# Context state sums of a state-space mixer as three products of rounded halves

## The chip, the cores and the metric

The kernel runs on one core of a Trainium2 chip. The metric is the device time of one launch in microseconds (us), as the median of several runs.

## What is computed

The program is a trunk of two layers over 256 latent and 256 context tokens of width 2048: a neighbourhood attention layer, then a bidirectional state-space mixer with 64 heads of 64 channels in 8 groups, and a final norm. The change acts in the second layer. There, for each direction, the context tokens are summed into a state of 64 x 128 for every head, which the latent tokens then read:

```python
xdt = xs * dt[..., None]                    # tokens weighted by their step
...
tail = jnp.exp(cs[:, -1:] - cs)[..., None]
state = (state * jnp.exp(cs[:, -1])[..., None, None]
         + jnp.einsum('bsgn,bsgkp->bgkpn', bc, xc * tail))
...
y = y + jnp.einsum('blgn,bgkpn->blgkp', cc, state) * jnp.exp(cs)[..., None]
```

The kernel folds dt and all decays into one factor for each context token and head, so that a state is one sum over the 256 context tokens.

## The kernel before

Nearly all of TensorE's time goes to projections. Each projection keeps its weights and activations as two rounded halves (a value rounded to the short float32 form, `fp32r`, and what is left of it), and makes three products: high by high, high by low, low by high (L373, L375, L377). ScalarE makes the high half of each weight tile (L353), VectorE the low half (L357). The second mixer walks over 8 groups of 4 pairs of heads. For each pair TensorE projects a 512-column tile, makes the states of the pair before (`states`), projects a 256-column tile, and makes the outputs of the pair before (`products`); the mixer's element-wise work runs beside it on the three other engines, in an order that is written out for each engine. The two state matmuls of a pair read plain float32 (`b_tok`, the weighted tokens `xdt`), while the products with the finished state read halves. A next 512-column tile starts when the products are issued and VectorE has made its low half.

Of the kernel before, what the change touches and what calls it, by code (L numbers as in the profile page):

```python
# [19 lines left out]
F32 = mybir.dt.float32  # L20
F32R = mybir.dt.float32r
ALU = mybir.AluOpType
# [3 lines left out]
P = 128  # L26
# [85 lines left out]
def trunk(nc, x, c, ctx, c_ctx, na_norm_w, na_ada_w, na_ada_b, na_w_in, na_rpb, na_w_out,  # L112
# [3 lines left out]
    with es:  # L116
# [20 lines left out]
        def region(kb, *dims, of=None):  # L137
            size = 1
            for d in dims:
                size *= d  # L140
            lo = int(kb * KB)
            assert lo + size <= 104 * KB
            v = (arena if of is None else of)[:, lo:lo + size]
            names = "abcd"[:len(dims)]
            if len(dims) > 1:
                v = v.rearrange("p (%s) -> p %s" % (" ".join(names), " ".join(names)),
                                **{n: d for n, d in zip(names[1:], dims[1:])})
            return v
# [21 lines left out]
        def y_place(act3, k):  # L170
# [60 lines left out]
        state_hi, state_lo = region(84.25, 2 * P, of=rounded), region(102.25, 2 * P, of=rounded)  # L231
        c_hi, c_lo = region(32, LAT, of=rounded), region(33, LAT, of=rounded)
        b_t = region(85.25, 2, LAT)
        b_tok = region(87.25, 2, P)
        c_t = region(88.25, LAT)
        cb_raw = region(89.25, 2, LAT)
        cb_m = region(91.25, 3 * LAT)
# [77 lines left out]
        s_zth = sem("ssd_z_tanh")  # L315
        s_x1, s_xdt, s_st, s_stev, s_y3 = (sem("x_tok_turned"), sem("xdt_ready"), sem("state_done"),
                                           sem("state_ready"), sem("y_products"))
        s_btr, s_btev, s_cb, s_cbev, s_cbm = (sem("b_turned"), sem("b_tok_ready"), sem("cb_done"),
                                              sem("cb_raw_ready"), sem("cb_masked"))
        s_csf, s_csh = [sem("cs_full0"), sem("cs_full1")], [sem("cs_half0"), sem("cs_half1")]  # L320
        s_dec, s_exp2, s_mix, s_e2, s_y = (sem("decay_arg"), sem("decay_ready"), sem("mix_ready"),
                                           sem("inter_decay"), sem("y_ready"))
# [238 lines left out]
        def _(pool):  # L561
# [161 lines left out]
            def make_mix(pair, turn):  # L723
# [4 lines left out]
                nc.gpsimd.tensor_tensor(flat, flat, w_cb.rearrange("p h s l -> p (h s l)"), ALU.mult)\  # L728
                  .then_inc(s_mix, 1)

            def add_square(pair, turn):
                pool.wait_ge(s_sqs, turn.at(pair + 1))
                pool.wait_ge(s_acs, turn.at(pair + 3))
                nc.gpsimd.tensor_tensor(acc[:, 0:LAT], acc[:, 0:LAT], sq_s, ALU.add).then_inc(s_acs, 1)

            def group_steps(g, first):
                t1, t4 = (Turn(), Turn()) if first else (Turn(g, 1), Turn(g, 4))
                if not first:
                    make_mix(-1, t4)
                    add_square(-2, t4)  # L740
                mask_cb(t1)
                if not first:
                    add_square(-1, t4)
                for j in range(PAIRS - 1):
                    make_mix(j, t4)
                    if j > 0:
                        add_square(j - 1, t4)

            group_steps(0, True)
            with pool.Fori(1, GROUPS) as i:  # L750
                group_steps(i, False)
            add_square(30, Turn())
            make_mix(31, Turn())
            add_square(31, Turn())
            pool.wait_ge(s_gb, 32)
# [9 lines left out]
        def _(act):  # L765
# [295 lines left out]
            def cb_by_dt(p, t1, t4):  # L1061
# [11 lines left out]
                                                    scale=dt)  # L1073
                last.then_inc(s_wdt, 1)

            def state_evac(p, t4):
                act.wait_ge(s_st, t4.at(p + 1))
                nc.scalar.activation(state_hi, bank[3][:, 0:2 * P], ACT.Copy).then_inc(s_stev, 1)
# [35 lines left out]
            def ssd_group(g, first, last=False):  # L1114
                t1, t4, t6, t10 = (Turn(),) * 4 if first else (Turn(g, 1), Turn(g, 4), Turn(g, 6), Turn(g, 10))
                if first:
                    hi_s(2, t10)
                    act.wait_ge(s_dtv, 1)
                    nc.scalar.activation(dt_e, dt_e, ACT.Exp).then_inc(s_dte, 1)
                    evac_conv(0, 0, t10, t6)  # L1120
                    act.wait_ge(s_dtu, 1)
                    nc.scalar.activation(dt_l, dt_u, ACT.Ln).then_inc(s_dtl, 1)
                    act.wait_ge(s_dtl, 1)
                    nc.scalar.activation(dt_r, dt_l, ACT.Exp, scale=-1.0).then_inc(s_dtl, 1)
                    act.wait_ge(s_raw[0], landed(N_SSD + 3, Turn()))
                    act.wait_ge(s_used, N_DT + 1)
                    nc.scalar.activation(w_hi[:, 0, :], raw[0], ACT.Copy).then_inc(s_hi, 1)
                else:
                    z_tanh_s(3, Turn(g, 10, -10))
                    hi_s(1, t10)  # L1130
                    decays(-1, t4)
                    square(-2, t4)
                    evac_conv(0, 0, t10, t6)
                    state_evac(-1, t4)
                    hi_s(2, t10)
                conv_tanh(0, t6)
                evac_conv(1, 1, t10, t6, 1)
                if not first:
                    hi_s(3, t10)
                conv_tanh(1, t6, 1)  # L1140
                if not first:
                    square(-1, t4)
                for j in range(PAIRS):
                    if last and j == PAIRS - 1:
                        last_pair(t1, t4, t6, t10)
                        return
                    evac_conv(2 + 2 * j, 2 + j, t10, t6)
                    if j > 0:
                        state_evac(j - 1, t4)
                    hi_s(4 + 2 * j, t10)  # L1150
                    if first and j == 0:
                        act.wait_ge(s_cs, 1)
                        act.dma_start(cs_scr, cs_row[:, 0:LAT]).then_inc(s_cst, 16)
                        nc.scalar.activation(dt_u[:, 0:CTX], cs_row[:, LAT:TOK], ACT.Exp, scale=-1.0,
                                             bias=dtb[:, 3:4]).then_inc(s_tail, 1)
                    if j == 0:
                        act.wait_ge(s_btr, t1.at(1))
                        nc.scalar.activation(b_tok.rearrange("p a b -> p (a b)"), bank[7][:, 0:2 * P], ACT.Copy)\
                          .then_inc(s_btev, 1)
                        act.wait_ge(s_conv, t6.at(2))  # L1160
                        nc.scalar.activation(c_hi, c_t, ACT.Copy).then_inc(s_chi, 1)
                    conv_tanh(2 + j, t6)
                    if j > 0:
                        cb_by_dt(j, t1, t4)
                    if j < PAIRS - 1:
                        z_tanh_s(j, t10)
                        hi_s(5 + 2 * j, t10)
                        if j == 0:
                            act.wait_ge(s_cb, t1.at(1))
                            if not first:  # L1170
                                act.wait_ge(s_cbm, t1.at(0))
                            nc.scalar.activation(cb_raw.rearrange("p a b -> p (a b)"), bank[6][:, :], ACT.Copy)\  # L1172
                              .then_inc(s_cbev, 1)
                        if j == 0:
                            cb_by_dt(0, t1, t4)
                        decays(j, t4)
                        if j > 0:
                            square(j - 1, t4)
# [26 lines left out]
            y_high(24, 28)  # L1205
            for i in range(6, 9):
                fin_hi(i)
            state_evac(-1, end)
            fin_hi(9)
            decays(-1, end)  # L1210
# [36 lines left out]
        def _(dve):  # L1247
# [546 lines left out]
            def ssd_group(g, first, last=False):  # L1794
# [31 lines left out]
                for j in range(PAIRS):  # L1826
# [14 lines left out]
                    if j < PAIRS - 1:  # L1841
                        z_gate_s(j, t10, t4)
                        if first and j == 0:
                            dve.wait_ge(s_ftr, 1)
                            nc.vector.tensor_copy(f_tok.rearrange("p a b -> p (a b)"), bank[4][:, :])\
                              .then_inc(s_fev, 1)
                            nc.vector.tensor_copy(cs_tok.rearrange("p a b -> p (a b)"), bank[5][:, 0:2 * P])\
                              .then_inc(s_fev, 1)
                            dve.wait_ge(s_fev, 2)
                            x_weighted(0, t4)  # L1850
                        lo_s(5 + 2 * j, t10)
                        if j == 0:
                            dve.wait_ge(s_chi, t1.at(1))
                            nc.vector.tensor_tensor(c_lo, c_t, c_hi.bitcast(F32), ALU.subtract)
                        if j > 0:
                            combine(j - 1, t4)
                        if not (first and j == 0):
                            x_weighted(j, t4)
                        decay_args(j, t4)
                        cb_diagonals(j, t4)  # L1860
# [90 lines left out]
        def _(pe):  # L1951
# [264 lines left out]

            def states(p, t4, group):

                pe.wait_ge(s_xdt, t4.at(p + 1))
                pe.wait_ge(s_btev, group)  # L2220
                for t in range(2):
                    mm = nc.tensor.matmul(bank[3][:, 0:2 * P], b_tok[:, t, :], xdt[:, :, t, :],  # L2222
                                          start=(t == 0), stop=(t == 1))
                mm.then_inc(s_st, 1)

            def products(p, t4):
# [161 lines left out]
```

## Time and profile before

| | value |
|---|---|
| time, median of 3 runs | 2078.53 us (2078.01 to 2082.38) |
| span of the profiled execution | 2075.9 us |
| TensorE (PE) busy | 2017.7 us, 97% |
| VectorE (DVE) busy | 1459.5 us, 70% |
| ScalarE (ACT) busy | 967.6 us, 47% |
| GpSimd (POOL) busy | 665.7 us, 32% |
| state matmuls L2222 | x128 records, 377 to 379 ns each |
| product of decays and weights, L728 POOL, 128x1024 | x32, mean 2392 ns |
| PE waits for the low half (L373 for L357), 1144 to 1945 us | 3.6 us in total, 7 times |

The profiled execution took about the time of the runs. PE is the engine that is nearly always busy. A plain float32 matmul appears as two records, so that the two state matmuls of a pair are four records. Records of matmuls overlap in time, so the cost of a row of them is read from their starts and not from the sum of their durations.

### The profile page before, as it was taken

The numbers are of one execution on the slowest core, as the hardware profiler recorded it, in microseconds if no ns is written. First come the engines' busy times: TensorE is split into PE (matmuls) and PEld (weight loads), VectorE is DVE, ScalarE is ACT, GpSimd is POOL, SyncE is SP. The second block draws the span as 40 slices with busy tenths as digits, with TensorE's granted clock in tenths as the row PEclk, the third lists the DMA queues.
The fourth block names the chain that finished last, engine by engine and source line by source line (L and its number), as shares of the span: only waits on it lengthen the run. The fifth ranks groups of instructions, "written<-read, shape, count | busy, mean of one in ns | idle before, by whom it ended". The sixth has DMA issues, their size and how long they took to land.

```text
span 2075.9 us, 31012 instructions
## 1 busy us (share of the span) xinstructions
PE 2017.7 (97%) x10458; PEld 1674.5 (81%) x10458; DVE 1459.5 (70%) x2076; ACT 967.6 (47%) x1398; POOL 665.7 (32%) x568
## 2 busy tenths in 40 slices
PE   5998999999999999999999999999999999999998
PEld 3567888888888888878878888888888888888886
DVE  5248777777777777774348877787878787777544
ACT  3244444455444544453355445445444544456443
POOL 1035666556565655635200111111112111110011
PEclk7999999999999999999999999999999999999999
DMA  9996667666666666656353554554554645556654
GB/s 352 338 261 140 168 177 184 174 173 168 172 174 178 178 171 173 164 141 172 102 152 98 149 147 125 144 147 125 143 149 114 167 116 147 138 148 199 226 184 153
DMA packets 422706, 349.23 MB, mean 168 GB/s; under 512 B 13600, under 2 KB 366464, under 8 KB 422016
## 3 DMA queue, kind: packets, MB, share of 16 engines
q1 hardware_dynamic: 397552, 273.43, 46.0%
q0 software_dynamic: 19968, 70.26, 14.1%
q10 hardware_dynamic: 5136, 4.89, 0.7%
q8 instruction: 28, 0.46, 0.1%
q14 instruction: 22, 0.18, 0.0%
HBM read 344.21 MB, written 4.33 MB: 168 GB/s over the span
## 4 chain that ended last, share of the span: by engine, by line
PE 82%; DVE 7%; DMA 4%; ACT 3%; issue 3%; POOL 1%; SPq 0%; DVEq 0%; POOLq 0%; ACTq 0%
PE bank L373 21%; PE bank L377 20%; PE bank L375 20%; DMA arena<-in_na_ada_w_dram 3%; PE bank L2303 3%; PE bank L2305 2%; PE bank L2304 2%; DVE w_lo L357 2%; PE bank L2241 1%; DVE arena L1647 1%; PE bank L2222 1%; PE bank L2107 1%; PE bank L1995 1%; PE bank L2022 1%; PE bank L2236 1%
## 5 line engine op out<-in xcount | busy, mean ns | idle before, releaser
L373 PE MATMUL bank<-act_hi,w_hi 128*128 128x512 f32 (+1 forms) x2448 | 906.0, 370 | 11.5 <-DVE w_lo L357 7.0
L377 PE MATMUL bank<-act_hi,w_lo 128*128 128x512 f32 (+1 forms) x2448 | 888.6, 363 | 0.0
L375 PE MATMUL bank<-act_lo,w_hi 128*128 128x512 f32 (+1 forms) x2448 | 888.0, 363 | 0.0
L357 DVE TENSOR_TENSOR w_lo<-arena,w_hi 128x2048 fp32r<-128x2048 f32 x184 | 435.2, 2365 | 210.8 <-ACT w_hi L353 147.9
L373 PEld LDWEIGHTS bank<-act_hi,w_hi 128*128 128x128 f32 x2448 | 462.7, 189 | 97.3 <-issue 14.4
L377 PEld LDWEIGHTS bank<-act_hi,w_lo 128*128 128x128 f32 x2448 | 462.5, 189 | 73.6
L375 PEld LDWEIGHTS bank<-act_lo,w_hi 128*128 128x128 f32 x2448 | 463.2, 189 | 68.8
L620 POOL TENSOR_TENSOR acc<-acc,arena 128x512 f32<-128x512 f32 x224 | 328.5, 1467 | 126.5 <-ACT arena L858 117.2
L353 ACT ACTIVATE w_hi<-arena 128x2048 fp32r<-128x2048 f32 x138 | 263.8, 1911 | 84.5 <-PE bank L2305 78.2
L1415 DVE SCALAR_TENSOR_TENSOR arena<-arena,cond_c 128x512 f32<-128x512 f32 x240 | 249.4, 1039 | 63.9 <-DMA arena<-in_ssd_ada_w_dram 37.6
L858 ACT ACTIVATE arena<-arena,cond_c 128x512 f32<-128x512 f32 x256 | 171.3, 720 | 261.1 <-POOL acc L620 151.0
L1647 DVE SCALAR_TENSOR_TENSOR arena<-arena,convc 128x512 f32<-128x512 f32 (+1 forms) x192 | 154.0, 802 | 105.6 <-ACT arena L1043 92.4
L728 POOL TENSOR_TENSOR arena<-arena 128x1024 f32<-128x1024 f32 x32 | 76.5, 2392 | 469.3 <-ACT arena L1059 439.9
L1059 ACT ACTIVATE arena<-arena 128x1024 f32<-128x1024 f32 x32 | 33.9, 1060 | 206.0 <-DVE arena L1699 206.0
L2303 PE MATMUL bank<-w_hi,act_hi 128*128 128x512 f32 x256 | 101.1, 395 | 1.9 <-DVE w_lo L357 1.9
L2305 PE MATMUL bank<-w_hi,act_lo 128*128 128x512 f32 x256 | 99.8, 390 | 0.0
L2304 PE MATMUL bank<-w_lo,act_hi 128*128 128x512 f32 x256 | 99.7, 389 | 0.0
L717 POOL TENSOR_SCALAR_AFFINE_SELECT arena<-arena 128x256 f32<-128x256 f32 (+1 forms) x32 | 21.9, 717 | 206.5 <-ACT arena L1172 206.5
L901 ACT ACTIVATE w_hi<-arena 128x2048 fp32r<-128x2048 f32 x43 | 82.0, 1908 | 0.0
L605 POOL DMA_DIRECT2D arena<-in_ssd_ada_w_dram x96 | 68.3, 712 | 33.5 <-DVE arena L1415 25.9
L1048 ACT ACTIVATE arena<-arena 128x512 f32<-128x512 f32 (+1 forms) x48 | 28.6, 597 | 101.4 <-DVE arena L1647 101.4
L1072 ACT ACTIVATE arena<-arena 128x256 f32<-128x256 f32 x128 | 54.3, 495 | 24.2 <-POOL arena L717 24.2
(253 smaller groups left out, 2157.8 us busy)
## 6 DMA issues: line engine op xcount, KB each, us to landing
arena<-in_ssd_w_in_dram SPq DMA_DIRECT2D x81, 1024.0 KB, 6.0
arena<-in_na_w_in_dram SPq DMA_DIRECT2D x58, 1024.0 KB, 7.3
arena<-in_ssd_ada_w_dram POOLq DMA_DIRECT2D x96, 512.0 KB, 4.1
arena<-in_na_ada_w_dram SPq DMA_DIRECT2D x64, 512.0 KB, 8.0
arena<-in_ssd_w_out_dram SPq DMA_DIRECT2D x32, 1024.0 KB, 5.1
arena<-in_na_ada_w_dram POOLq DMA_DIRECT2D x32, 512.0 KB, 4.2
arena<-in_na_w_out_dram SPq DMA_DIRECT2D x16, 1024.0 KB, 6.3
arena<-cs_scr SPq DMA_DIRECT2D x64, 256.0 KB, 5.5
```

The lines of the kernel that those rows point to most:

```text
L353: nc.scalar.activation(w_hi[:, n0 % 2, :], raw[slot], ACT.Copy).then_inc(s_hi, 1)
L357: nc.vector.tensor_tensor(w_lo[:, n0 % 2, :], raw[slot], w_hi[:, n0 % 2, :].bitcast(F32), ALU.subtract).then_inc(s_lo, 1)
L373: nc.tensor.matmul(out[:, 0:cols], hi[:, w], act_hi3[:, k, 0:cols], start=(k == 0), stop=False)
L375: nc.tensor.matmul(out[:, 0:cols], hi[:, w], act_lo3[:, k, 0:cols], start=False, stop=False)
L377: mm = nc.tensor.matmul(out[:, 0:cols], lo[:, w], act_hi3[:, k, 0:cols], start=False, stop=(k == KT - 1))
L620: nc.gpsimd.tensor_tensor(acc[:, :], acc[:, :], prod[:, h, :], ALU.add).then_inc(s_gp, 1)
L858: m = nc.scalar.activation(prod[:, h, :], ada_buf[l % 2][:, h, :], ACT.Copy, scale=cond_c[:, k, 1:2])
L1415: m = nc.vector.scalar_tensor_tensor(ada_acc, ada_buf[l % 2][:, h, :], cond_c[:, k, 0:1], ada_acc, ALU.mult, ALU.add)
L1647: m = nc.vector.scalar_tensor_tensor(u, xp[:, 0:segs, k:k + LAT], col(48 + 48 * k), u, ALU.mult, ALU.add)
L2303: nc.tensor.matmul(b[:, :], hi, w_hi[:, n % 2, w], start=(k == 0), stop=False)
L2304: nc.tensor.matmul(b[:, :], hi, w_lo[:, n % 2, w], start=False, stop=False)
L2305: mm = nc.tensor.matmul(b[:, :], lo, w_hi[:, n % 2, w], start=False, stop=(k == IT - 1))
```

## The change

The state sum becomes three products of halves for each of its two 128-token tiles. `b_tok` is split into `b_hi` (ScalarE) and `b_lo` (VectorE, once for each group); the weighted tokens are split for each pair into `xdt_hi` (ScalarE) and `xdt_lo` (GpSimd, written over `xdt` itself). `xdt_hi` lies in the place of `inter`. The four instructions and their waits are put into the engines' written order.

```diff
@@ -231,7 +231,8 @@
         state_hi, state_lo = region(84.25, 2 * P, of=rounded), region(102.25, 2 * P, of=rounded)
         c_hi, c_lo = region(32, LAT, of=rounded), region(33, LAT, of=rounded)
         b_t = region(85.25, 2, LAT)
-        b_tok = region(87.25, 2, P)
+        xdt_hi, xdt_lo = [region(kb, 2, 2, P, of=rounded) for kb in (34, 81.25)]
+        b_hi, b_lo = region(87.25, 2, P, of=rounded), region(83.25, 2, P, of=rounded)
         c_t = region(88.25, LAT)
         cb_raw = region(89.25, 2, LAT)
         cb_m = region(91.25, 3 * LAT)
@@ -315,8 +316,9 @@
         s_zth = sem("ssd_z_tanh")
         s_x1, s_xdt, s_st, s_stev, s_y3 = (sem("x_tok_turned"), sem("xdt_ready"), sem("state_done"),
                                            sem("state_ready"), sem("y_products"))
-        s_btr, s_btev, s_cb, s_cbev, s_cbm = (sem("b_turned"), sem("b_tok_ready"), sem("cb_done"),
-                                              sem("cb_raw_ready"), sem("cb_masked"))
+        s_xdh, s_xdl = sem("xdt_hi_ready"), sem("xdt_lo_ready")
+        s_btr, s_bhi, s_btev, s_cb, s_cbev, s_cbm = (sem("b_turned"), sem("b_hi_ready"), sem("b_lo_ready"),
+                                                     sem("cb_done"), sem("cb_raw_ready"), sem("cb_masked"))
         s_csf, s_csh = [sem("cs_full0"), sem("cs_full1")], [sem("cs_half0"), sem("cs_half1")]
         s_dec, s_exp2, s_mix, s_e2, s_y = (sem("decay_arg"), sem("decay_ready"), sem("mix_ready"),
                                            sem("inter_decay"), sem("y_ready"))
@@ -728,6 +730,13 @@
                 nc.gpsimd.tensor_tensor(flat, flat, w_cb.rearrange("p h s l -> p (h s l)"), ALU.mult)\
                   .then_inc(s_mix, 1)
 
+            def tokens_low(pair, turn):
+
+                pool.wait_ge(s_xdh, turn.at(pair + 1))
+                flat = lambda v: v.rearrange("p d t n -> p (d t n)")
+                nc.gpsimd.tensor_tensor(flat(xdt_lo), flat(xdt), flat(xdt_hi).bitcast(F32), ALU.subtract)\
+                  .then_inc(s_xdl, 1)
+
             def add_square(pair, turn):
                 pool.wait_ge(s_sqs, turn.at(pair + 1))
                 pool.wait_ge(s_acs, turn.at(pair + 3))
@@ -736,12 +745,14 @@
             def group_steps(g, first):
                 t1, t4 = (Turn(), Turn()) if first else (Turn(g, 1), Turn(g, 4))
                 if not first:
+                    tokens_low(-1, t4)
                     make_mix(-1, t4)
                     add_square(-2, t4)
                 mask_cb(t1)
                 if not first:
                     add_square(-1, t4)
                 for j in range(PAIRS - 1):
+                    tokens_low(j, t4)
                     make_mix(j, t4)
                     if j > 0:
                         add_square(j - 1, t4)
@@ -750,6 +761,7 @@
             with pool.Fori(1, GROUPS) as i:
                 group_steps(i, False)
             add_square(30, Turn())
+            tokens_low(31, Turn())
             make_mix(31, Turn())
             add_square(31, Turn())
             pool.wait_ge(s_gb, 32)
@@ -1073,6 +1085,12 @@
                                                     scale=dt)
                 last.then_inc(s_wdt, 1)
 
+            def tokens_high(p, t4):
+
+                act.wait_ge(s_xdt, t4.at(p + 1))
+                nc.scalar.activation(xdt_hi.rearrange("p d t n -> p (d t n)"), xdt.rearrange("p d t n -> p (d t n)"),
+                                     ACT.Copy).then_inc(s_xdh, 1)
+
             def state_evac(p, t4):
                 act.wait_ge(s_st, t4.at(p + 1))
                 nc.scalar.activation(state_hi, bank[3][:, 0:2 * P], ACT.Copy).then_inc(s_stev, 1)
@@ -1128,6 +1146,7 @@
                 else:
                     z_tanh_s(3, Turn(g, 10, -10))
                     hi_s(1, t10)
+                    tokens_high(-1, t4)
                     decays(-1, t4)
                     square(-2, t4)
                     evac_conv(0, 0, t10, t6)
@@ -1155,8 +1174,8 @@
                                              bias=dtb[:, 3:4]).then_inc(s_tail, 1)
                     if j == 0:
                         act.wait_ge(s_btr, t1.at(1))
-                        nc.scalar.activation(b_tok.rearrange("p a b -> p (a b)"), bank[7][:, 0:2 * P], ACT.Copy)\
-                          .then_inc(s_btev, 1)
+                        nc.scalar.activation(b_hi.rearrange("p a b -> p (a b)"), bank[7][:, 0:2 * P], ACT.Copy)\
+                          .then_inc(s_bhi, 1)
                         act.wait_ge(s_conv, t6.at(2))
                         nc.scalar.activation(c_hi, c_t, ACT.Copy).then_inc(s_chi, 1)
                     conv_tanh(2 + j, t6)
@@ -1173,6 +1192,7 @@
                               .then_inc(s_cbev, 1)
                         if j == 0:
                             cb_by_dt(0, t1, t4)
+                        tokens_high(j, t4)
                         decays(j, t4)
                         if j > 0:
                             square(j - 1, t4)
@@ -1205,6 +1225,7 @@
             y_high(24, 28)
             for i in range(6, 9):
                 fin_hi(i)
+            tokens_high(-1, end)
             state_evac(-1, end)
             fin_hi(9)
             decays(-1, end)
@@ -1850,6 +1871,10 @@
                             x_weighted(0, t4)
                         lo_s(5 + 2 * j, t10)
                         if j == 0:
+                            dve.wait_ge(s_bhi, t1.at(1))
+                            nc.vector.tensor_tensor(b_lo.rearrange("p a b -> p (a b)"), bank[7][:, 0:2 * P],
+                                                    b_hi.rearrange("p a b -> p (a b)").bitcast(F32),
+                                                    ALU.subtract).then_inc(s_btev, 1)
                             dve.wait_ge(s_chi, t1.at(1))
                             nc.vector.tensor_tensor(c_lo, c_t, c_hi.bitcast(F32), ALU.subtract)
                         if j > 0:
@@ -2216,11 +2241,12 @@
 
             def states(p, t4, group):
 
-                pe.wait_ge(s_xdt, t4.at(p + 1))
+                pe.wait_ge(s_xdl, t4.at(p + 1))
                 pe.wait_ge(s_btev, group)
                 for t in range(2):
-                    mm = nc.tensor.matmul(bank[3][:, 0:2 * P], b_tok[:, t, :], xdt[:, :, t, :],
-                                          start=(t == 0), stop=(t == 1))
+                    for n, (b, x) in enumerate(((b_hi, xdt_hi), (b_lo, xdt_hi), (b_hi, xdt_lo))):
+                        mm = nc.tensor.matmul(bank[3][:, 0:2 * P], b[:, t, :], x[:, :, t, :],
+                                              start=(t == 0 and n == 0), stop=(t == 1 and n == 2))
                 mm.then_inc(s_st, 1)
 
             def products(p, t4):
```

## Rows read from the trace of the kernel before

**Rows 1.** Timeline of PE, third pair of a group: start us, us, engine, line, operation, count.

```profile
1462.26 1.02 PE L2222 MATMUL bank<-arena 128*128 128x256 f32 x4
...
1463.23 0.28 PE L375 MATMUL bank<-act_lo,w_hi 128*128 128x256 f32 x1
...
1468.86 0.88 PE L2236 MATMUL bank<-rounded 128*128 128x256 f32 x6
...
1470.68 0.50 PE L373 MATMUL bank<-act_hi,w_hi 128*128 128x512 f32 x1
```

**Rows 2.** Timeline of DVE and POOL, the same columns, same group.

```profile
1467.78 2.29 DVE L357 TENSOR_TENSOR w_lo<-arena,w_hi 128x2048 fp32r<-128x2048 f32 x1
...
1435.43 0.74 POOL L734 TENSOR_TENSOR acc<-acc,arena 128x256 f32<-128x256 f32 x1
```

**Rows 3.** Timeline of DVE, line 1684 in two pairs.

```profile
1435.63 0.69 DVE L1684 TENSOR_SCALAR arena<-arena,col_d 128x256 f32<-128x256 f32 x1
...
1457.47 0.35 DVE L1684 TENSOR_SCALAR arena<-arena,col_d 128x256 f32<-128x256 f32 x1
```

## The prediction

> TensorE bounds this stretch: it is 97% busy over the span, and waits only 3.6 us in the whole mixer for low halves of weights. So what the change takes off TensorE's row of matmuls should show in full, as long as its feeders keep up.
>
> What goes: from the start of the state matmuls at 1462.26 to the second projection matmul at 1463.23 are 0.97 us; less one 0.12 us step, the plain float32 states cost 0.85 us a pair [rows 1]. Six matmuls of halves in the same shape took 0.88 us with a last one of 0.28, so they follow each other every 0.12 us and cost 0.72 us [rows 1]. The change saves about 0.13 us a pair, 4.3 us over 32 pairs, which alone would give 2074.2 us.
>
> What comes: a 128x512 copy on ScalarE (about 0.6 us) and a 128x512 subtraction on GpSimd, an estimated 1.3 us from 2.39 us for 1024 columns, 32 times each. They follow the weighted tokens and end before the states are due, so they aren't on TensorE's path. But GpSimd now works while VectorE makes the decay arguments. VectorE's multiply at L1684 took 0.69 us beside a GpSimd addition and 0.35 us alone [rows 2, 3]. I expect VectorE to lose 0.4 to 0.8 us a pair there, and the exponential, the evacuation of the projection and the next low half to move with it. That half ends at 1470.07, and its tile starts at 1470.68: slack of 0.6 us, from which the gain itself takes 0.13 [rows 1, 2]. So two pairs of each group's four, whose evacuation hardly waits for TensorE now, may lose about 0.25 us each, 4 us in all. The likeliest time is 2078.0 us.
>
> The strongest way to slower: GpSimd holds VectorE off for the full 1.3 us; then 16 pairs stall about 0.8 us each, 13 us less 4.3, and the kernel takes 2087 us.
>
> Range 2072.5 to 2086 us. Chances: faster by over 0.2% 0.24, within 0.2% 0.46, slower by over 0.2% 0.30.

## The result and the profile after

The changed kernel takes 2096.31 us (median of 5 runs, 2095.96 to 2097.40) against 2078.53 us before: a ratio of 1.0087, with a 95% interval of 1.0076 to 1.0098, which is 15.8 to 20.4 us slower. The spans of the two profiled executions differ by 2095.6 - 2075.9 = 19.7 us.

The page of the changed kernel: busy time by engine, the chain of waits by engine, and two groups of instructions (busy us, mean ns of one | idle before them, and what ended it).

```profile
PE 2017.0 (96%) x10522; PEld 1675.1 (80%) x10522; DVE 1497.4 (71%) x2084; ACT 985.0 (47%) x1430; POOL 715.7 (34%) x600
...
PE 57%; DVE 18%; issue 10%; ACT 8%; DMA 4%; POOL 2%; DVEq 1%; ACTq 1%; SPq 0%; POOLq 0%
...
L375 PE MATMUL bank<-act_hi,w_hi 128*128 128x512 f32 (+1 forms) x2448 | 900.7, 368 | 29.9 <-DVE w_lo L359 25.7
...
L737 POOL TENSOR_TENSOR rounded<-arena,rounded 128x512 fp32r<-128x512 f32 x32 | 47.2, 1475 | 348.0 <-ACT rounded L1091 348.0
```

The chain of waits of the kernel before, by engine:

```profile
PE 82%; DVE 7%; DMA 4%; ACT 3%; issue 3%; POOL 1%; SPq 0%; DVEq 0%; POOLq 0%; ACTq 0%
```

VectorE is busy 38 us longer although its only new work is eight subtractions of 256 columns. TensorE has the same busy time, but its share of the chain that ended last fell from 82% to 57%. Who TensorE waited for in the mixer (1144 to 1970 us; us in total, times, longest), where it was 3.6 us before:

```profile
PE bank L375 <- DVE w_lo L359: 22.8, 22, 1.7
```

Seen from TensorE over one group period of the changed kernel, from the end of one group into the next (start, duration, count, idle time and what ended it), the lines that answer to [rows 1]:

```profile
1401.55 0.49 PE L375 MATMUL bank<-act_hi,w_hi 128*128 128x512 f32 x1 [1.64 <-DVE w_lo L359]
...
1440.18 0.50 PE L375 MATMUL bank<-act_hi,w_hi 128*128 128x512 f32 x1 [0.74 <-DVE w_lo L359]
...
1471.50 0.88 PE L2248 MATMUL bank<-rounded 128*128 128x256 f32 x6
1472.21 0.28 PE L375 MATMUL bank<-act_hi,w_hi 128*128 128x256 f32 x1
...
1480.56 0.50 PE L375 MATMUL bank<-act_hi,w_hi 128*128 128x512 f32 x1 [0.69 <-DVE w_lo L359]
```

The matmuls did what they were meant to do: six products of halves hold the row for 1472.21 - 1471.50 = 0.71 us, where the four plain records held it for 0.85. But three times a group TensorE now stands idle, 0.69, 1.64 and 0.74 us, until a weight tile's low half is ready.

The timelines of VectorE and then GpSimd in the changed kernel, to be read beside [rows 2] and [rows 3]:

```profile
1466.86 0.34 DVE L1705 TENSOR_SCALAR arena<-arena,col_d 128x256 f32<-128x256 f32 x1
1467.11 2.17 DVE L1715 TENSOR_SCALAR arena<-arena 128x256 f32<-128x256 f32 x4
1469.43 1.67 DVE L1720 SCALAR_TENSOR_TENSOR arena<-arena 128x256 f32<-128x256 f32 x4 [0.15 <-DVE arena L1715]
...
1478.21 2.29 DVE L359 TENSOR_TENSOR w_lo<-arena,w_hi 128x2048 fp32r<-128x2048 f32 x1
...
1488.56 2.18 DVE L1715 TENSOR_SCALAR arena<-arena 128x256 f32<-128x256 f32 x4
```

```profile
1467.68 1.45 POOL L737 TENSOR_TENSOR rounded<-arena,rounded 128x512 fp32r<-128x512 f32 x1 [14.58 <-ACT rounded L1091]
```

Four decay differences (L1715, subtractions with one tensor input in SBUF, the on-chip memory, and one scalar for each partition) take 2.17 us; the same four took 1.13 or 1.14 us before, as L1694. They end at 1469.28, 0.15 us behind GpSimd's subtraction (1467.68 + 1.45 = 1469.13). One of the four alone shows it: it starts at 1467.90, and lasts 1.38 us where a usual one lasts 0.35. Before the next four instructions it gave no idle time beyond the usual 0.15 us, so the wait lies inside the recorded duration. VectorE did not get slower there; it stood still until GpSimd was done, which the runs with shorter GpSimd operations below bear out.

### The profile page after: what moved, and what is told of

Its sections match the earlier page's. It is cut to its first block, busy times and chain, and to the rows that moved or that the text cites. A ratio compares the mean times of both kernels' runs of the same rounds, so it can differ in the third digit from the quotient of the medians.

```text
span 2095.6 us, 31212 instructions
## 1 busy us (share of the span) xinstructions
PE 2017.0 (96%) x10522; PEld 1675.1 (80%) x10522; DVE 1497.4 (71%) x2084; ACT 985.0 (47%) x1430; POOL 715.7 (34%) x600
## 4 chain that ended last, share of the span: by engine, by line
PE 57%; DVE 18%; issue 10%; ACT 8%; DMA 4%; POOL 2%; DVEq 1%; ACTq 1%; SPq 0%; POOLq 0%
PE bank L375 14%; PE bank L379 13%; PE bank L377 13%; DVE arena L1668 5%; DMA arena<-in_na_ada_w_dram 3%; DVE w_lo L359 3%; ACT w_hi L355 2%; PE bank L2329 2%; PE bank L2331 2%; PE bank L2330 2%; DVE arena L1715 2%; ACT arena L1055 1%; ACT arena L1084 1%; PE bank L2132 1%; PE bank L2020 1%
## 5 line engine op out<-in xcount | busy, mean ns | idle before, releaser
L737 POOL TENSOR_TENSOR rounded<-arena,rounded 128x512 fp32r<-128x512 f32 x32 | 47.2, 1475 | 348.0 <-ACT rounded L1091 348.0
L1091 ACT ACTIVATE rounded<-arena 128x512 fp32r<-128x512 f32 x32 | 20.1, 628 | 132.8 <-DVE arena L1698 132.8
```

## Why that reaches TensorE: a loop without TensorE in it

In the kernel before, these instructions of VectorE come once a pair, and the states' matmuls on TensorE too (two timelines of the kernel before: VectorE over the four turns of a group, and TensorE over the long turn between two groups and one turn inside):

```profile
1400.47 1.13 DVE L1694 TENSOR_SCALAR arena<-arena 128x256 f32<-128x256 f32 x4
...
1436.24 1.13 DVE L1694 TENSOR_SCALAR arena<-arena 128x256 f32<-128x256 f32 x4
...
1457.73 1.14 DVE L1694 TENSOR_SCALAR arena<-arena 128x256 f32<-128x256 f32 x4
...
1478.14 1.13 DVE L1694 TENSOR_SCALAR arena<-arena 128x256 f32<-128x256 f32 x4
...
1498.57 1.13 DVE L1694 TENSOR_SCALAR arena<-arena 128x256 f32<-128x256 f32 x4
```

```profile
1404.04 1.02 PE L2222 MATMUL bank<-arena 128*128 128x256 f32 x4
...
1442.32 1.02 PE L2222 MATMUL bank<-arena 128*128 128x256 f32 x4
...
1462.26 1.02 PE L2222 MATMUL bank<-arena 128*128 128x256 f32 x4
```

From 1457.73 to 1478.14 and to 1498.57 VectorE's turn takes 20.41 and 20.43 us (ScalarE's evacuation of the projection waited 0.36 us for TensorE in the first of the two and not at all in the second, so that wait doesn't set the turn), while TensorE's turn inside a group takes 1462.26 - 1442.32 = 19.94 us. Inside a group VectorE already falls back by 0.5 us a pair, and catches up in the long turn between groups (1442.32 - 1404.04 = 38.28 us). The chain of waits of the changed kernel shows what the turn is made of. Over 1467 to 1488.5 us its seven longest pieces (start, us, what; "issue" is time in which the engine waited for nothing that the profile shows):

```profile
1467.20 2.09 DVE arena L1715 x4
1472.89 0.78 ACT arena L1055
1473.80 1.46 DVE arena L1668
1475.50 0.83 issue
1479.27 1.29 ACT arena L1084 x3
1480.82 1.81 ACT w_hi L355
1482.85 2.02 issue
```

Decay differences, ScalarE's evacuation of the projection with the bias, VectorE's convolution, ScalarE's four scaled copies and a high half of weights, VectorE's low half, and round again to the next differences: no piece is TensorE's. The turn of the changed kernel is 1488.56 - 1467.11 = 21.45 us, 1.04 us more than 20.41. That is just what the four decay differences gained, 2.17 - 1.13.

Four holds fall in a group, one for each pair, and they don't count alike. From VectorE's differences to the next ones, over the same four turns of the changed kernel:

```profile
1409.50 2.18 DVE L1715 TENSOR_SCALAR arena<-arena 128x256 f32<-128x256 f32 x4
...
1445.46 1.13 DVE L1715 TENSOR_SCALAR arena<-arena 128x256 f32<-128x256 f32 x4
...
1510.05 2.17 DVE L1715 TENSOR_SCALAR arena<-arena 128x256 f32<-128x256 f32 x4
```

| turn of VectorE, us | before | changed | longer by |
|---|---|---|---|
| last pair into the next group | 35.77 | 35.96 | 0.19 |
| first pair | 21.49 | 21.65 | 0.16 |
| second pair | 20.41 | 21.45 | 1.04 |
| third pair | 20.43 | 21.49 | 1.06 |

In the first two turns waits give way: in the first pair ScalarE stood 2.23 us for TensorE before and 1.29 us after; in the long turn VectorE stood 2.52 us for ScalarE's evacuation of a projection and then 1.93 us. In the last two nothing gives way, and the hold counts in full. TensorE's turn inside a group is 1471.50 - 1451.69 = 19.81 us when it doesn't wait. After the second pair's hold its slack is used up (0.69 us of waiting), and after the third's it waits the whole difference of the two turns, 21.45 - 19.81 = 1.64 us. Measured on TensorE from states to states (two timelines, the kernel before and the changed one), a group grew from 1404.04 - 1305.93 = 98.11 us to 1413.04 - 1312.46 = 100.58 us:

```profile
1305.93 1.02 PE L2222 MATMUL bank<-arena 128*128 128x256 f32 x4
```

```profile
1312.46 0.88 PE L2248 MATMUL bank<-rounded 128*128 128x256 f32 x6
...
1413.04 0.88 PE L2248 MATMUL bank<-rounded 128*128 128x256 f32 x6
...
1451.69 0.88 PE L2248 MATMUL bank<-rounded 128*128 128x256 f32 x6
```

That is 2.47 us more, as VectorE's four turns together are (2.45 us). The account over the span: up to the last states of the first group 4.1 us (1207.84 to 1211.92), six group periods from there 14.7 us (588.57 to 603.29), what follows 0.9 us, in all 19.7 us.

## The experiments

The theory: GpSimd's subtraction holds VectorE still, and VectorE's turn then sets the pace. The rivals: ScalarE's copy ahead of its exponentials, the new low half of `b_tok`, or the six products themselves. The runs without the full low half leave out a part of the state sum; they are read for their time alone. The first three runs shared their runs of the kernel before (2079.31 us), the last two theirs (2076.63 us); so ratios are compared.

### The change without GpSimd's subtraction

```diff
             def tokens_low(pair, turn):
 
-                pool.wait_ge(s_xdh, turn.at(pair + 1))
-                flat = lambda v: v.rearrange("p d t n -> p (d t n)")
-                nc.gpsimd.tensor_tensor(flat(xdt_lo), flat(xdt), flat(xdt_hi).bitcast(F32), ALU.subtract)\
-                  .then_inc(s_xdl, 1)
+                pass
...
-                pe.wait_ge(s_xdl, t4.at(p + 1))
+                pe.wait_ge(s_xdh, t4.at(p + 1))
...
-                    for n, (b, x) in enumerate(((b_hi, xdt_hi), (b_lo, xdt_hi), (b_hi, xdt_lo))):
+                    for n, (b, x) in enumerate(((b_hi, xdt_hi), (b_lo, xdt_hi), (b_hi, xdt_hi))):
```

> The changed kernel without GpSimd's subtraction: the low half of the weighted tokens is not made, and the third product reads the high half again, so TensorE still does six products of halves, ScalarE still copies and VectorE still makes b_lo. Theory A (GpSimd's subtraction of two operands holds VectorE still while it runs, and what comes after VectorE then reaches the next weight tile late): VectorE's four decay differences fall from 2.18 us back to 1.14, TensorE's waits for low halves of weights from 22.8 us to about 4, and the time is 2074 us, 4 us under the kernel before. Rival B (ScalarE's copy ahead of its exponentials, b_lo, or the six products cost the time): 2092 us or more, with the waits for low halves still about 20 us.

Measured: 2077.31 us, ratio 0.9988 (0.9978 to 0.9999). TensorE's waits for low halves are 6.3 us. From this kernel's timelines of VectorE and of TensorE:

```profile
1359.88 1.14 DVE L1712 TENSOR_SCALAR arena<-arena 128x256 f32<-128x256 f32 x4
...
1380.32 1.14 DVE L1712 TENSOR_SCALAR arena<-arena 128x256 f32<-128x256 f32 x4
```

```profile
1306.31 0.88 PE L2245 MATMUL bank<-rounded 128*128 128x256 f32 x6
...
1404.31 0.88 PE L2245 MATMUL bank<-rounded 128*128 128x256 f32 x6
```

The whole loss is gone with this one instruction, though the copy, the low half of `b_tok` and the six products are all there: the rivals fall. But the 4 us of gain that the theory gave is hardly there: the ratio means 2.5 us (0.2 to 4.6), and the trace shows why it should be small. VectorE's turn is 1380.32 - 1359.88 = 20.44 us as ever, and a group takes 98.00 us against 98.11, where four rows of matmuls shorter by 0.14 us would make it 0.56 us shorter. What TensorE saves inside a group it mostly waits for at the next low half (6.3 us of waits against the 3.6 of the kernel before).

### The kernel before with the split alone

ScalarE's copy and GpSimd's subtraction stay; the matmuls are the two plain ones again, the low half of `b_tok` isn't made, and nobody reads the tokens' halves. Against the changed kernel:

```diff
...
-                nc.gpsimd.tensor_tensor(flat(xdt_lo), flat(xdt), flat(xdt_hi).bitcast(F32), ALU.subtract)\
+                nc.gpsimd.tensor_tensor(flat(xdt_hi), flat(xdt), flat(xdt_hi).bitcast(F32), ALU.subtract)\
                   .then_inc(s_xdl, 1)
...
-                    for n, (b, x) in enumerate(((b_hi, xdt_hi), (b_lo, xdt_hi), (b_hi, xdt_lo))):
-                        mm = nc.tensor.matmul(bank[3][:, 0:2 * P], b[:, t, :], x[:, :, t, :],
-                                              start=(t == 0 and n == 0), stop=(t == 1 and n == 2))
+                    mm = nc.tensor.matmul(bank[3][:, 0:2 * P], b_tok[:, t, :], xdt[:, :, t, :],
+                                          start=(t == 0), stop=(t == 1))
```

> The kernel before, with the weighted tokens split all the same: ScalarE makes the high half, GpSimd the low half (written over the high half), nobody reads it, and the states wait for it; the states are the two plain float32 matmuls, and b_lo is not made. Theory A (GpSimd's subtraction holds VectorE): the loss is here in full without the change's matmuls; TensorE's row is 0.14 us a pair longer than in the changed kernel where it isn't waiting, its waits for low halves are 19 to 23 us, and the time is 2096 to 2101 us. Rival B (the six products or b_lo cost the time): 2078 to 2080 us, as the kernel before.

Measured: 2097.17 us, ratio 1.0087 (1.0063 to 1.0111), waits for low halves 20.8 us. The old matmuls with the copy and the new subtraction lose as much as the whole change, and the run without the subtraction has shown that the loss isn't the copy's. From this kernel's timeline of VectorE, a turn of 1385.41 - 1363.93 = 21.48 us:

```profile
1363.93 2.17 DVE L1715 TENSOR_SCALAR arena<-arena 128x256 f32<-128x256 f32 x4
...
1385.41 2.17 DVE L1715 TENSOR_SCALAR arena<-arena 128x256 f32<-128x256 f32 x4
```

### The subtraction on VectorE itself

GpSimd's subtraction is taken out (`tokens_low` is empty), and VectorE makes it between its decay differences and the four instructions behind them:

```diff
...
+                dve.wait_ge(s_xdh, t4.at(p + 1))
+                flat = lambda v: v.rearrange("p d t n -> p (d t n)")
+                nc.vector.tensor_tensor(flat(xdt_lo), flat(xdt), flat(xdt_hi).bitcast(F32), ALU.subtract)\
+                  .then_inc(s_xdl, 1)
                 step.wait()
```

> The changed kernel with the low half of the weighted tokens made by VectorE, between the first and the second four of its decay instructions, and none of it on GpSimd; nothing is left out. Theory A (what costs is the time that VectorE's chain is lengthened by): the chain gets about 0.6 us longer, by one 128x512 subtraction of two operands, in place of 1.04 us; TensorE's waits for low halves are 10 to 14 us, and the time is 2084 to 2090 us. Rival B (the copy, b_lo or the products cost the time, whoever subtracts): 2095 us or more. Rival C (only a held port costs, VectorE has room for 0.6 us more): 2074 to 2077 us.

Measured: 2081.96 us, ratio 1.0013 (1.0002 to 1.0023), waits 10.9 us. The waits are in the range expected, the time is 2 us under it. From its timeline of VectorE:

```profile
1360.58 1.14 DVE L1712 TENSOR_SCALAR arena<-arena 128x256 f32<-128x256 f32 x4
1361.63 0.68 DVE L1716 TENSOR_TENSOR rounded<-arena,rounded 128x512 fp32r<-128x512 f32 x1
1362.23 1.67 DVE L1721 SCALAR_TENSOR_TENSOR arena<-arena 128x256 f32<-128x256 f32 x4
...
1381.37 1.14 DVE L1712 TENSOR_SCALAR arena<-arena 128x256 f32<-128x256 f32 x4
```

The turn is 20.79 us, 0.35 more than without the subtraction and not 0.6: the subtraction also fills the 0.15 us in which VectorE used to wait for its own results, and overlaps its neighbours. It does all of the changed computation, and VectorE's turn grows by a third of what it grows when GpSimd does the work (1.01 us). A mere wait of the states for a low half of the tokens is ruled out too, for here they wait for it as well.

### GpSimd subtracts half as many columns

The low half is made for one direction only, and the third product reads the high half again:

```diff
-                flat = lambda v: v.rearrange("p d t n -> p (d t n)")
+                flat = lambda v: v[:, 0, :, :].rearrange("p t n -> p (t n)")
...
-                    for n, (b, x) in enumerate(((b_hi, xdt_hi), (b_lo, xdt_hi), (b_hi, xdt_lo))):
+                    for n, (b, x) in enumerate(((b_hi, xdt_hi), (b_lo, xdt_hi), (b_hi, xdt_hi))):
```

> The changed kernel with GpSimd's subtraction over 256 columns in place of 512: the low half is made for one direction only, and the third product reads the high half again. Theory A (VectorE stands still until GpSimd's operation has ended): GpSimd's operation is over about 0.75 us after its start, so the four decay differences take about 1.5 us (1.14 alone, 2.18 beside the full subtraction), a pair inside a group takes VectorE 20.8 us (20.4 without the subtraction, 21.45 with the full one), and the time is 2079 to 2084 us. Rival B (a fixed price of any GpSimd operation there, such as its start or its signals): the differences take 2.18 us and the time is 2092 us or more. Rival C (GpSimd's rate of access only slows VectorE in part): the differences stay under 1.3 us.

Measured: 2084.10 us, ratio 1.0032 (1.0019 to 1.0044), waits 11.9 us. Timelines of VectorE and GpSimd in this kernel:

```profile
1385.36 1.62 DVE L1715 TENSOR_SCALAR arena<-arena 128x256 f32<-128x256 f32 x4
...
1406.30 1.62 DVE L1715 TENSOR_SCALAR arena<-arena 128x256 f32<-128x256 f32 x4
```

```profile
1385.93 0.90 POOL L737 TENSOR_TENSOR rounded<-arena,rounded 128x256 fp32r<-128x256 f32 x1 [13.28 <-ACT rounded L1091]
```

GpSimd ends at 1386.83, VectorE's four at 1386.98, 0.15 us behind it again. GpSimd's operation took 0.90 us and not the 0.75 us expected, so the four (1.62 us) and the turn (20.94 us) came out 0.12 and 0.14 us above the expectation, and the time 0.1 us above its range. The price follows the length of GpSimd's operation, so it is no fixed price; and with a mere slowing the four wouldn't end at the same distance behind GpSimd's end.

### GpSimd fills with zeros instead

The fill stands where the subtraction stood, and again the third product reads the high half. The added increment of `s_sel` delays nothing: a surplus count can't hold up a wait.

```diff
+                pool.sem_inc(s_sel, 1)
                 flat = lambda v: v.rearrange("p d t n -> p (d t n)")
-                nc.gpsimd.tensor_tensor(flat(xdt_lo), flat(xdt), flat(xdt_hi).bitcast(F32), ALU.subtract)\
+                nc.gpsimd.memset(flat(xdt).bitcast(mybir.dt.bfloat16), 0.0)\
                   .then_inc(s_xdl, 1)
...
-                    for n, (b, x) in enumerate(((b_hi, xdt_hi), (b_lo, xdt_hi), (b_hi, xdt_lo))):
+                    for n, (b, x) in enumerate(((b_hi, xdt_hi), (b_lo, xdt_hi), (b_hi, xdt_hi))):
```

> The changed kernel with GpSimd filling the low half's place with zeros in place of the subtraction, as 1024 elements of two bytes a partition: the low half is not made, and the third product reads the high half again. The fill reads nothing from SBUF. Theory A1 (any GpSimd operation on SBUF holds VectorE's multiplies with one SBUF input while it runs): the four decay differences take longer than 1.14 us by about as much as the fill's end lies behind their usual end, and the fourth ends just behind the fill. Theory A2 (GpSimd holds VectorE only when it reads operands): the differences take 1.14 us whatever the fill's length, and the time is about 2077 us.

Measured: 2089.70 us in one run, beside a median of 2076.63 us before (ratio 1.0063, one run and no interval), waits 18.2 us. Timelines of VectorE and GpSimd:

```profile
1384.66 1.91 DVE L1716 TENSOR_SCALAR arena<-arena 128x256 f32<-128x256 f32 x4
...
1405.89 1.91 DVE L1716 TENSOR_SCALAR arena<-arena 128x256 f32<-128x256 f32 x4
```

```profile
1385.31 1.12 POOL L738 MEMSET arena<- 128x1024 bf16 x1 [13.35 <-ACT rounded L1092]
```

The fill reads nothing, ends at 1386.43, and VectorE's four end at 1386.57, 0.14 us behind it. So no operand that GpSimd reads is needed to hold these VectorE instructions. In the three kernels with a GpSimd operation there, the four differences end 0.13 to 0.16 us behind its end, in every pair but a group's first and the mixer's last. Side by side:

| GpSimd beside the decay differences | its length, us | the four differences, us | VectorE's turn, us | ratio to before |
|---|---|---|---|---|
| nothing | - | 1.14 | 20.44 | 0.9988 |
| subtraction, 256 columns | 0.90 | 1.62 | 20.94 | 1.0032 |
| fill | 1.12 | 1.91 | 21.23 | 1.0063 |
| subtraction, 512 columns (the change) | 1.45 | 2.17 | 21.45 | 1.0087 |

## Why the prediction was wrong

The main cause of the measured 17.8 us: the new GpSimd subtraction (1.45 us, once a pair) holds VectorE still while it runs. Four VectorE instructions that take 1.14 us took 2.17 us beside it, and VectorE's turn for a pair, which was already longer than TensorE's (20.41 us against 19.94), became 21.45 us. With the subtraction alone taken out of the changed kernel the time was 2077.3 us; with it and ScalarE's copy put into the kernel before, and nothing else of the change, the time was 2097.2 us.

- **The saving of the matmuls, forecast as 0.13 us a pair, was right in TensorE's row and wrong in the time.** The row of state matmuls shows 0.71 us in place of 0.85. The forecast said that TensorE bounds the stretch since it is 97% busy and waits only 3.6 us for low halves, so that a saving would show in full, 4.3 us (0.13 times 32 is 4.2; its terms also add up to 2078.2 us, where it says 2078.0). In the changed kernel without the subtraction the time fell by 0.12% only (0.01% to 0.22%), 2.5 us with an interval of 0.2 to 4.6, and TensorE waited 6.3 us. The loop of VectorE and ScalarE had 20.4 us a pair inside a group in both, and there the saving turned mostly into waits: a group took 98.00 us against 98.11.
- **That GpSimd's work would cost VectorE time was right; the size, 0.4 to 0.8 us a pair, was too small.** It is 1.04 us a pair inside a group. The forecast named a hold over the full length as the way to slower, with 1.3 us; the subtraction took 1.45, of which the first 0.3 us lay beside a decay difference that was under way already.
- **The step that failed most: the slack in front of TensorE's next weight tile was taken as 0.6 us for every pair anew, so that of VectorE's delay only 0.25 us would be left in two pairs of a group's four.** Two pairs it was, but there the delay counted in full. Inside a group VectorE's instructions form a loop with ScalarE's, and TensorE no longer appears in it, so a delay is not forgotten from one pair to the next: VectorE's turns in these two pairs grew by 1.04 and 1.06 us, TensorE's waits there came to 0.69 and 1.64 us, and the slack was there once a group. In the other two turns of a group waits of ScalarE and VectorE gave way, and VectorE's turns grew by 0.16 and 0.19 us only. A group got 2.47 us longer (98.11 to 100.58 us), six group periods 14.7 us and the first group about 4, against the 4 us of loss forecast for the whole kernel. The forecast's worst case, 2087 us, was far too mild for the same two reasons: it too took the slack from each pair, and it set 4.3 us of saving against the loss.
- **How it could have been read from the kernel before:** the starts of one VectorE instruction in successive pairs stand 20.41 and 20.43 us apart, and the states' matmuls 19.94. Where a feeder's turn is longer than that of the engine it feeds, it runs down the other's slack from turn to turn, whatever the busy shares say. TensorE's long turn between two groups (38.28 us) was where VectorE caught up. Here VectorE was busy 79% of a group (77.20 of 98.11 us), and its turn was still the longer one, since much of the rest was waiting for ScalarE.
- **That the added copy and subtraction end before the states are due was right, but for two waits.** For the low half of the tokens TensorE's weight loads waited 1.0 us in all; 22.8 us of TensorE's waits are for low halves of weights.

The Trainium skill, on its page SBUF — State Buffer, section "SBUF: two separate sides", says of the ports that VectorE and GpSimd share: "The shared pair is an **exclusive lock**, not a bandwidth split"; whoever starts first keeps it for its whole instruction, and VectorE wants it for its two-port modes, or for two SBUF inputs when GpSimd's operation reads SBUF. The traces agree: with GpSimd's operation 0.90, 1.12 and 1.45 us long, VectorE's four one-input decay differences ended 0.14 or 0.15 us behind it, and in the first pair of a group, where the subtraction falls on VectorE's instructions with two SBUF inputs, four of those took 2.76 us in place of 1.67. By that rule the forecast's own way to slower, a hold over the full length, was the one to expect; it put 1.3 us on it, an estimate, and 1.04 us were measured.

## What to carry to other kernels

GpSimd is idle most of the time in such a kernel, but work moved there isn't free: put it where VectorE waits anyway, or VectorE can lose most of its length (1.04 us for a subtraction of 1.45 us here). Before counting on the slack in front of one wait, compare the period of each engine's repeating instruction: if a feeder's period is the longer one, its delays add up from turn to turn, and a saving on the busiest engine turns into waiting. And an operation of 0.68 us on the loaded engine can be cheaper than 1.45 us on the idle one: made by VectorE itself, the subtraction lengthened the turn by 0.35 us and the kernel took 2082.0 us, against 2096.3 with GpSimd.

## What the hardware showed that was not expected

A fill by GpSimd, which only writes, holds VectorE's one-input float32 instructions as a subtraction with two inputs does (a fill of 1.12 us, and four decay differences of 1.91 us in place of 1.14).

GpSimd seems to be held in turn. With the low half made for one direction only, its subtraction of 256 columns took 0.74 us in most groups' first pairs and once 2.33 us; that one started at 1933.17 us, beside a low half that VectorE had begun at 1932.61 and that took 2.29 us. In the kernel before, an affine select of 128 or 256 columns took up to 1.93 us where its median is 0.40 us, and the one at 1432.50 us lies beside a low half that had begun at 1431.88. No run was made to test this.
